# Retention scores, values and state summed by chunks of 256 tokens; the sample pair as one block of 64 rows; chunk-wise waits in two products

### What is the reference?

```python
def _retention_block(q, k, v, state, log_g):
    L = q.shape[1]
    idx = jnp.arange(L, dtype=jnp.float32)
    diff = idx[:, None] - idx[None, :]
    decay = jnp.where(diff >= 0.0, jnp.exp(log_g[:, None, None] * jnp.maximum(diff, 0.0)), 0.0)
    scores = jnp.einsum("bqhd,bkhd->bhqk", q, k) * decay[None]
    inner = jnp.einsum("bhqk,bkhe->bqhe", scores, v)
    q_dec = jnp.exp(log_g[None, :] * (idx[:, None] + 1.0))
    cross = jnp.einsum("bqhd,bhde->bqhe", q, state) * q_dec[None, :, :, None]
    k_dec = jnp.exp(log_g[None, :] * (L - 1.0 - idx[:, None]))
    new_state = (jnp.exp(log_g * L)[None, :, None, None] * state
                 + jnp.einsum("bkhd,bkhe->bhde", k * k_dec[None, :, :, None], v))
    return inner + cross, new_state
```

### What was edited?

A pass of 512 prompt tokens is cut into two chunks of 256 for retention. Scores are made within a chunk only (256 and 128 columns per pair of key blocks, both in one PSUM bank). The state's increment of the first chunk (`kv0`) is made ahead of the rows, in two banks that stay held; VectorE adds the old state to it (ScalarE copies it where there is no old state) and writes the middle state to the second slot of `Sbf`; the rows of the second chunk take it in the query-state product; then the second chunk's increment is summed onto the same banks. `R2` and `ON` become two tasks per prompt head, one for each chunk. The sample's two sequences become one block of 64 rows with a mask that keeps them apart. The mask is one table for all heads, and each row of the scores is scaled by a table column. In `D`, the first `yc` and `yr` products wait for their inputs part by part, and in `E` the first block runs seven of eight steps of both halves before it needs the last merged part. The task list of the later periods is written out as a table; its order is otherwise as it was.

```diff
-            self.n = 32
+            self.n = 64
...
-        self.rb = [(si, ib, o + ib * self.n, slot) for si, (o, L, slot) in enumerate(self.segs) for ib in range(L // self.n)]
+        self.rb = [(ib, tok0) for ib, (tok0, nb) in enumerate(self.blocks)]
...
-        return rb if self.smp else [0, 4, 7, 9][rb]
+        return rb if self.smp else [0, 2, 3, 5][rb]
+
+    def keys_seen(self, rb):
+
+        return (self.n, 0) if self.smp else ((256, 0), (128, 256))[rb % 2]
+
+    def part(self, a):
+
+        return (a, 0, range(len(self.rb))) if self.smp else (a[0], a[1], range(2 * a[1], 2 * a[1] + 2))
...
-        order += [("R2", A, a), ("SO", A, a), ("ON", A, a), ("V", S, a), ("SG", S, a), ("R1", S, a), ("R1", B, a), ("SG", B, a),
-                  ("M", A, 9 + 3 * a), ("R2", S, a), ("ON", S, a), ("R2", B, a), ("SO", B, a), ("OT", A, a), ("ON", B, a), ("OT", S, a), ("SO", S, a),
+        order += [("R2", A, (a, 0)), ("R2", A, (a, 1)), ("SO", A, a), ("ON", A, (a, 0)), ("ON", A, (a, 1)), ("V", S, a), ("SG", S, a), ("R1", S, a), ("R1", B, a), ("SG", B, a),
+                  ("M", A, 9 + 3 * a), ("R2", S, a), ("ON", S, a), ("R2", B, (a, 0)), ("R2", B, (a, 1)), ("SO", B, a), ("OT", A, a), ("ON", B, (a, 0)), ("ON", B, (a, 1)), ("OT", S, a), ("SO", S, a),
...
+LATER_HEADS = [
+    ("R2", "P", (0, 0)), ("ON", "P", (0, 0)), ("R2", "P", (0, 1)), ("ON", "P", (0, 1)), ("V", "P", 2), ("R1", "P", 1), ("END", "B", 0), ("OT", "P", 0),
...
+        def mid_ready(P, a):
+
+            return (act_done, act.at("mid", P.idx, a)) if P.zero else (dve_done, dve.at("mid", P.idx, a))
...
+            def keys_and_values(P, a, si, c, rbs):
+
+                t.wait_ge(dve_done, dve.at("ktok", P.idx, a, rbs[-1]))
+                if c:
+                    t.wait_ge(*mid_ready(P, a))
+                for e in range(2):
+                    ps = bank("kv", P.idx, a, si, e) if c else open_bank("kv", P.idx, a, si, e, hold=not P.smp)
+                    o, L = P.segs[si][:2] if P.smp else (0, 128)
+                    for rb in rbs:
+                        i = t.matmul(ps[:, :], lhsT=ktv(P, rb)[o:o + L, e * 128:(e + 1) * 128], rhs=vv(P, a, rb)[o:o + L, :],
+                                     start=rb == rbs[0] and c == 0, stop=rb == rbs[-1], skip_group_check=c == 1)
+                    i.then_inc(pe_done, pe.step(("kv0" if c == 0 and not P.smp else "kv", P.idx, a, si, e)))
...
                 elif kind == "R1":
                     t.wait_ge(dve_done, dve.at("qk", p, a, 1))
-                    for rb, (si, ib, t0, slot) in enumerate(P.rb):
-
-                        end = P.segs[si][0] + P.segs[si][1]
-                        ps = open_bank("sc", p, a, rb)
+                    for rb, (ib, t0) in enumerate(P.rb):
+
+                        w, c0 = P.keys_seen(rb)
+                        if c0 == 0:
+                            ps = open_bank("sc", p, a, rb)
                         for e in range(2):
-                            i = t.matmul(ps[:n, 0:end - t0], lhsT=qkv(P, a, 1, e)[:, t0:t0 + n], rhs=qkv(P, a, 0, e)[:, t0:end],
+                            i = t.matmul(ps[:n, c0:c0 + w], lhsT=qkv(P, a, 1, e)[:, t0:t0 + n], rhs=qkv(P, a, 0, e)[:, t0:t0 + w],
                                          start=e == 0, stop=e == 1)
                         i.then_inc(pe_done, pe.step(("sc", p, a, rb)))
                     pt = open_bank("kt", p, a)[:].bitcast(BF16)
-                    for rb, (si, ib, t0, slot) in enumerate(P.rb):
+                    for rb, (ib, t0) in enumerate(P.rb):
                         for e in range(2):
                             i = t.transpose(out=pt[:n, rb * 256 + e * 128:rb * 256 + (e + 1) * 128], in_=qkv(P, a, 1, e)[:, t0:t0 + n],
                                             identity=idb[:, :])
                     i.then_inc(pe_done, pe.step(("kt", p, a)))
                 elif kind == "R2":
-                    t.wait_ge(act_done, act.at("v", p, a, len(P.rb) - 1))
-                    if not P.zero:
+                    a, c, rbs = P.part(a)
+                    t.wait_ge(act_done, act.at("v", p, a, rbs[-1]))
+                    if not P.smp and c == 0:
+                        keys_and_values(P, a, 0, 0, rbs)
+                    if not P.zero and c == 0:
                         t.wait_ge(act_done, act.at("Sbf", p, a, len(P.segs) - 1))
-                    for rb, (si, ib, t0, slot) in enumerate(P.rb):
+                    for rb in rbs:
+                        ib, t0 = P.rb[rb]
                         ps = open_bank("o", p, a, rb)
+                        for si, (o, L, slot) in enumerate(P.segs) if P.smp else ():
+                            for e in range(2):
+                                t.matmul(ps[o:o + L, :], lhsT=qkv(P, a, 0, e)[:, o:o + L], rhs=Sbf[:, si, e, :],
+                                         start=e == 0, stop=False, skip_group_check=True)
                         t.wait_ge(dve_done, dve.at("smT", p, a, rb))
-                        for jb in range(ib + 1):
+                        first_jb = 2 * c
+                        for jb in range(first_jb, ib + 1):
                             i = t.matmul(ps[:n, :], lhsT=smv(P, P.score(rb - ib + jb) + ib - jb), rhs=vv(P, a, rb - ib + jb),
-                                         start=jb == 0, stop=P.zero and jb == ib)
-                        if not P.zero:
+                                         start=jb == first_jb and not P.smp, stop=(P.smp or P.zero and c == 0) and jb == ib,
+                                         skip_group_check=P.smp)
+                        if c:
+                            t.wait_ge(*mid_ready(P, a))
+                        if not P.smp and (c or not P.zero):
                             for e in range(2):
-                                i = t.matmul(ps[:n, :], lhsT=qkv(P, a, 0, e)[:, t0:t0 + n], rhs=Sbf[:, si if P.smp else a % 2, e, :],
-                                             start=False, stop=e == 1)
+                                i = t.matmul(ps[:n, :], lhsT=qkv(P, a, 0, e)[:, t0:t0 + n], rhs=Sbf[:, c, e, :], start=False, stop=e == 1)
                         i.then_inc(pe_done, pe.step(("o", p, a, rb)))
-                    t.wait_ge(dve_done, dve.at("ktok", p, a, len(P.rb) - 1))
-                    for si in range(len(P.segs)):
-                        rbs = [rb for rb, x in enumerate(P.rb) if x[0] == si]
+                    if P.smp:
+                        for si in range(len(P.segs)):
+                            keys_and_values(P, a, si, 0, [0])
+                    elif c:
+                        keys_and_values(P, a, 0, 1, rbs)
                         for e in range(2):
-                            ps = open_bank("kv", p, a, si, e)
-                            for rb in rbs:
-                                i = t.matmul(ps[:, :], lhsT=ktv(P, rb)[:, e * 128:(e + 1) * 128], rhs=vv(P, a, rb),
-                                             start=rb == rbs[0], stop=rb == rbs[-1])
-                            i.then_inc(pe_done, pe.step(("kv", p, a, si, e)))
+                            banks.let_go(("kv", p, a, 0, e))
...
-                    t.wait_ge(dve_done, dve.at("bgc", p, 7))
                     for kc in range(8):
+                        if a == 0:
+                            t.wait_ge(dve_done, dve.at("bgc", p, kc))
                         i = t.matmul(ps[:, 0:T], lhsT=woc[:, kc * 256 + (a % 2) * 128:kc * 256 + (a % 2 + 1) * 128],
                                      rhs=bgcv(P)[:, kc, 0:T], start=kc == 0, stop=kc == 7)
                     i.then_inc(pe_done, pe.step(("yc", p, a), pan_c))
                     wor, pan_r = panel(P, kind, "wor", a)
                     ps = open_bank("yr", p, a)
-                    t.wait_ge(dve_done, dve.at("gated", p, 3, len(P.rb) - 1))
                     for kc in range(16):
+                        if a == 0 and kc % 4 == 0:
+                            t.wait_ge(dve_done, dve.at("gated", p, kc // 4, len(P.rb) - 1))
                         i = t.matmul(ps[:, 0:T], lhsT=wor[:, kc * 128:(kc + 1) * 128], rhs=gatedv(P)[:, kc, 0:T],
                                      start=kc == 0, stop=kc == 15)
                     i.then_inc(pe_done, pe.step(("yr", p, a), pan_r))
                 elif kind == "E":
                     b, chs = parts(a)
                     tok0, nb = P.blocks[b]
-                    if b == 0:
-                        t.wait_ge(pool_done, pool.at("merged", p, 7))
+                    kc0 = 7 if b == 0 else 8
+                    wout = {(ch, half): panel(P, kind, "wout", ch, half) for ch in chs for half in range(2)}
                     for ch in chs:
-                        wout = [panel(P, kind, "wout", ch, half) for half in range(2)]
-                        ps = open_bank("mix", p, b, ch)
-                        for kc in range(8):
-                            i = t.matmul(ps[:nb, :], lhsT=mergedv(P)[:, kc, tok0:tok0 + nb],
```

(143 more changed lines are left out.)

97 lines of the change are left out of this document (22 added, 75 removed), and 30 rows, old and new, of tables (LAST_REST, LATER_HEADS, LATER_REST).

### Where does the old version spend its time?

How to read it: one execution, slowest core, us unless ns; L and a number is a source line. 1 busy time by engine, 2 the same in 40 slices (tenths; PEclk the granted TensorE clock), 3 DMA queues, 4 the chain that set the end, 5 groups by cost and what they waited for, 6 DMA issues and landing times.

```text
span 3184.3 us, 51673 instructions; the slowest of 8 cores (3161.6 to 3184.3 us)
## 1 busy us (share of the span) xinstructions
PE 2998.0 (94%) x16008; PEld 1412.9 (44%) x16008; DVE 1638.8 (51%) x3246; ACT 1021.9 (32%) x1817; POOL 929.6 (29%) x1075
## 2 busy tenths in 40 slices
PE   4899999989999999999999999999999999999987
PEld 2344444434444444444444444444444444444443
DVE  3656451266636635465464635556364744557155
ACT  3322321164413325132531325222351325322141
POOL 1111126335154324222431314212241214213132
PEclk9899999999999999999999999999999999999999
DMA  9476576647774434434444454444444344444433
GB/s 214 103 179 149 134 160 142 176 95 191 160 243 152 171 130 166 154 121 173 145 152 146 133 205 161 157 142 162 148 152 139 126 176 149 152 132 150 142 119 120
DMA packets 140568, 487.47 MB, mean 153 GB/s; under 512 B 17808, under 2 KB 18320, under 8 KB 139280
## 3 DMA queue, kind: packets, MB, share of 16 engines
q1 hardware_dynamic: 116032, 401.64, 37.3%
q0 software_dynamic: 22544, 82.06, 13.4%
q10 hardware_dynamic: 1728, 0.46, 0.1%
HBM read 466.87 MB, written 79.09 MB: 171 GB/s over the span
## 4 chain that ended last, share of the span: by engine, by line
PE 80%; DVE 6%; DMA 5%; issue 3%; ACT 3%; POOL 2%; SPq 1%; DVEq 0%; ACTq 0%; POOLq 0%
PE ps L1066 18%; PE ps L1090 8%; PE ps L954 7%; PE ps L1021 7%; PE ps L963 7%; PE ps L938 7%; PE ps L1029 6%; PE ps L1043 6%; PE ps L1036 3%; PE ps L1055 3%; DMA wbf<-ring 2%; PE ps L990 2%; DVE tmp L1456 1%; DMA ring<-wpan 1%; PE ps L994 1%
## 5 line engine op out<-in xcount | busy, mean ns | idle before, releaser
L1066 PE MATMUL ps<-hT,ring 128*128 128x512 bf16 (+1 forms) x2816 | 615.0, 380 | 9.0 <-ACT hT L1151 6.4
L1066 PEld LDWEIGHTS ps<-hT,ring 128*128 128x128 bf16 x2816 | 275.5, 99 | 336.2 <-issue 18.9
L1021 PE MATMUL ps<-hT,ring 128*128 128x512 bf16 x1536 | 355.8, 392 | 26.7 <-ACT onb L1203 20.0
L1502 DVE SCALAR_TENSOR_TENSOR tmp<-ps,fwt,tmp 128x511 f32<-128x511 f32 x352 | 262.9, 748 | 202.3 <-POOL tmp L1683 144.6
L1467 DVE TENSOR_TENSOR tmp<-tmp,ps 128x512 f32<-128x512 f32 x128 | 88.1, 688 | 416.7 <-PE ps L1036 211.9
L1090 PE MATMUL ps<-ring,gbuf 128*128 128x512 bf16 x1144 | 250.7, 379 | 2.1 <-DVE side L1290 1.0
L1021 PEld LDWEIGHTS ps<-hT,ring 128*128 128x128 bf16 x1536 | 151.8, 100 | 217.2 <-issue 54.1
L938 PE MATMUL ps<-hT,ring 128*128 128x512 bf16 x1024 | 234.0, 388 | 11.4 <-DVE mv L1271 7.5
L1029 PE MATMUL ps<-hT,ring 128*128 128x512 bf16 x1024 | 233.0, 381 | 3.7 <-DMA ring<-wbf 3.7
L954 PE MATMUL ps<-ring,hT 128*128 128x512 bf16 x1024 | 228.9, 381 | 4.9 <-DVE tr L1382 3.2
L1247 ACT ACTIVATE tmp<-ps,fwt 128x512 f32<-128x512 f32 x176 | 136.4, 777 | 291.8 <-PE ps L1066 232.2
(11 more groups left out here) (207 smaller groups left out, 4203.6 us busy)
## 6 DMA issues: line engine op xcount, KB each, us to landing
ring<-wbf SPq DMA_DIRECT2D x576, 512.0 KB, 3.7
ring<-wpan POOLq DMA_DIRECT2D x94, 512.0 KB, 7.9
wbf<-ring SPq DMA_DIRECT2D x94, 512.0 KB, 7.7
yp<-xa POOLq DMA_DIRECT2D x30, 512.0 KB, 3.6
xa<-xp SPq DMA_DIRECT2D x28, 512.0 KB, 10.7
ring<-wmod POOLq DMA_DIRECT2D x24, 512.0 KB, 9.7
rs_o<-S_p SPq DMA_DIRECT2D x16, 512.0 KB, 6.1
seqrow<-grow SPq DMA_DIRECT2D x6, 1024.0 KB, 7.6
```

The costliest lines, as they stand in the source:

```text
L1021: i = t.matmul(ps[:, 0:T], lhsT=wk[:, kc * 256 + off:kc * 256 + off + 128], rhs=h[:, kc, 0:T], start=kc == 0, stop=kc == 7)
L1066: i = t.matmul(ps[:, t0:T], lhsT=wf[:, kc * 256 + off:kc * 256 + off + 128], rhs=h[:, kc, t0:T], start=kc == 0, stop=kc == 7)
L1502: v.scalar_tensor_tensor(out=y[:, o + 2 - k:o + L], in0=fa[:, o:o + L - 2 + k], scalar=fwt[:, f, k:k + 1], in1=y[:, o + 2 - k:o + L], op0= ...
```

### What were the times without the change?

| what | value |
|---|---|
| time, median of 3 runs | 3291.98 us (3188.25 to 3579.88) |
| time of the profiled execution | 3185.89 us |
| its span on the slowest core (core 5) | 3184.3 us (cores 3161.6 to 3184.3) |
| granted TensorE clock, mean by core | 0.980 to 0.984 |
| TensorE matmuls busy | 2998.0 us, 94% of the span, 16008 instructions |
| VectorE, ScalarE, GpSimd busy | 1638.8, 1021.9, 929.6 us (51%, 32%, 29%) |
| TensorE on the chain that ended last | 80% of the span |

### What did the forecast say?

TensorE was taken to bound the kernel (busy 2998.0 of 3184.3 us). Work removed 45, less waits 15, plus relief 10 gave 40 us off the profiled 3185.89: 3148 us predicted, between 3115 and 3185.

### What happened to the run time?

The kernel now needs 1.3% less time.

The kernel became a little faster, by 1.3%. Against the kernel before on the same chips the ratio of the times is 0.9873, with a 95% interval of 0.9858 to 0.9887, which is 40 us (36 to 45) of 3189.54.

What follows compares the result with a forecast made beforehand.

Steps and rivals of the forecast that it cites:

- the chunks 29 us (work 36, waits 15, relief 8): Prompt retention in chunks of 256: less TensorE work gives 36 us, middle-state waits cost 15, earlier normalised rows give 8.
- the sample 9 us: Sample as one block: value projection loses 32 of its 64 products, 7 us; small sample products give 2 us.
- the chunk-wise wait of the output product: Output product waits for its merged inputs part by part: 2 us gained.
- Work removed, 45 us: TensorE loses about 45 us of work over score-value, scores and sample products, shortening the span nearly one for one.
- The middle state's wait, 5 us for the later passes: Passes 2 to 7: VectorE's two 0.64 us steps just covered by 1.6 us of TensorE products; 5 us for 24 heads.
- strongest way to the other side: Middle state late in every head, 2 us for each of 32, wait at the end not relieved: about 3200 us.
- The middle state's wait in the first period, 10 us: Passes 0 and 1: in pass 1 ScalarE makes the state behind normalising the sample's rows; both passes cost 10 us.
- The relief, 8 us at the convolution and 2 us at the output product: Half of each head's rows normalised earlier takes 8 of 20.0 us at the convolution; chunk-wise output wait takes 2 more.

### Why the prediction held, and which of its steps did not

The forecast was 3148 us and about 40 us of gain; the profiled execution took 3148.01 us where it had taken 3185.89, and the ratio of 0.9873 gives 40 us. The sum held because errors of opposite sign met, which is luck. By its parts the prediction had given the chunks 29 us (work 36, waits 15, relief 8), the sample 9 us and the chunk-wise wait of the output product 2 us. Run alone, these parts gave 23, 5 and 12 us.

**The main cause.** The kernel is faster because TensorE has less to do and stands less early in the program, and because one product no longer waits for its last input; each part ran alone. The retention in chunks alone took 0.9929 of the time before (23 us), the chunk-wise waits alone 0.9962 (12 us), the sample's single block alone 0.9984 (5 us); their product is 0.9875, and all together measured 0.9873. TensorE's busy time fell by 2998.0 - 2952.9 = 45.1 us.

**Work removed, 45 us: right as busy time, wrong as its worth.** The prediction said that work taken from TensorE shortens the span nearly one for one. With 128 products of 512 columns added to the changed kernel, as many as the chunks had saved in score times value (29 us by their pitch of 0.227 us), it became only 14 us slower (4 to 25). They were added at the scores, so this prices work there. In the heads 0 to 2 of a later pass such a product costs nearly its price (2.3 of 2.7 us a pass, in five of the six passes); at the last head it costs nothing, because TensorE waits for VectorE behind it in any case. This is the first step that failed.

**The middle state's wait, 5 us for the later passes: far too small.** With no middle state made in those passes the kernel took 0.9789 of the time before, 27 us less than the changed one. That run leaves out VectorE's two steps together with the wait, so it prices both. The prediction set VectorE's 1.3 us against the 1.6 us of products that TensorE runs meanwhile, as if VectorE were free when the input is ready. It is not: at the last head it still has one and a half convolution tasks in its list. There TensorE stands 2.9 to 3.0 us for a PSUM bank and 2.9 to 4.5 us for the middle state in each later pass, where the kernel before stood 1.0 us in that head. The stop also costs clock. In the stretch from the first convolution product to the first branch product the clock stood at half for 3.9 us a pass before and 7.3 us after (mean of the six passes and 8 cores), and the mean of a score-value product rose from 394 to 425 ns. The prediction named this as its strongest way to the other side, a late middle state since the engines serve their lists in order, and gave it 2 us a head. It came in full at one head in four, the last; head 2 waited 0.4 to 0.6 us, heads 0 and 1 not at all. Without the middle state the stretch with the last head became 4.5 to 5.3 us shorter a pass.

**The middle state's wait in the first period, 10 us: too large.** TensorE stood 0.4 us there ahead of its query-state products, and its stop behind ScalarE's normalising of the sample's rows went from 8.9 to 7.7 us. That stretch, up to the first convolution product, gave 25 us, the largest gain of all; the chunks alone gave 16.5 us of it without having fewer products there: 8.1 us less busy (narrower scores, higher clock) and 8.3 us less standing. Of the latter 4.9 us are the sample's transposes, which stop for a PSUM bank until ScalarE has normalised pass 1's first rows out of it (6.9 us before, 2.0 with the chunks alone); ScalarE begins this earlier, since it needs the statistics of half of the head's rows and not of all. The prediction had no term for that.

**The relief, 8 us at the convolution and 2 us at the output product: too small.** The convolution's wait for normalised rows, 20.0 us before, vanished. It did not come out as 20 us, since the last head's new stops (named above, for a bank and for the middle state) lie just ahead of it. Nor did it merely hide behind them: with no middle state made it did not come back, and the largest wait that stood there instead took 5.5 us. The output product's waits gave about 10 us in place of 2: the prediction priced only the 2.5 us that the profile put down to the merged parts, and not the 8.0 us put down to VectorE's `hT`. Those were the same wait under another name: the output product began 0.46 us after GpSimd's last merged part in all five passes where `hT` was named, and 0.50 us after it in the last one, where the merged parts were. With the chunk-wise waits alone the stretch from the branch products to the output product shrank by 9.7 us.

**The sample, 9 us: right as work, 5 us in time.** Alone it made TensorE 11.3 us less busy up to the first convolution product on the slowest core, and the sample's transposes then waited 9.6 us, where they had waited 6.9, for the PSUM bank that holds pass 1's first rows until ScalarE has normalised them.

**What stays open.** On the changed kernel, moving the third convolution task behind the last head's rows did not help (0.9893 of the time before): VectorE came 4.1 us sooner to the middle state and TensorE 8.2 us sooner to its wait. Whether a move of the second convolution task, or of GpSimd's two steps beside it, removes the stop was not tried. How the 8.1 us of less busy time in the first stretch divide between scores and clock is read from two traces, not isolated.

### What carries over to other kernels?

A step put between two products of the busiest engine is priced by where the helper engine stands in its own list at that moment, and not by the step's duration alone (here 1.3 us of steps, and a stop of 2.9 to 4.5 us at one head and none at two others); look at the helper's timeline ahead of each such place, and ask for each place separately. Work removed from the busiest engine is worth its time only in stretches where that engine does not wait at the end (here 14 us of 29), so a sum over the whole program should be split by stretch first. When a group's busy time moves without its count, look for a stop that moved: the half-clock products behind it go into the busy time of whatever comes next.

### What did the runs show of the hardware?

VectorE's step with two inputs in SBUF (L1512) is held up by GpSimd's elementwise steps that read SBUF. The pair of L1512 takes 1.61 us alone. It takes 4.83 us in the changed kernel beside GpSimd's multiplication of 2.35 us and addition of 2.60 us; in the kernel before and in the one with the moved task the long pair is there too (4.82 and 4.83 us). Each instruction of the pair (2.08 and 2.65 us, where one takes 0.75 alone) ended 0.55 us after one of GpSimd's two. GpSimd lost little: alone its two steps took 2.36 and 2.35 us. The Trainium skill, page "SBUF — State Buffer", section "Who interferes with whom", says that a VectorE instruction with two SBUF inputs contends with a GpSimd instruction that reads SBUF, and that the port pair the two engines share is an exclusive lock. The trace agrees, since VectorE's instructions last until GpSimd's end and are not slowed by a share.

The clock's price is plain in one group. In the kernel with the moved task, four products of 128x512 took 1.03 us at full clock (2.4 GHz) in head 2 and 1.91 us at half (1.2 GHz) in the last head, behind the 7.33 us stop. The Trainium skill, page "TensorE: Matmul & The Clock Gate", Part 1, gives these two levels, and all clock records in the traces of the kernels before and after are one or the other. On three of the other traces some records show 0.812, the longest that of the kernel without a middle state (152 and 156 us on two cores). The mean clock of the slowest core was 0.980 before and 0.979 after, so what changed is where the half-clock stretches fall.
